# Router of an encoder kernel: expert 0's rows made ahead of the lo parts of all rows, and logits that wait for each group of four products

## Chip, cores and metric

The kernel runs on one core of one Trainium2 chip. The metric is device microseconds (us) of one execution; lower is better. The time before is the median of three runs. One further execution was profiled; all rows of the trace come from that one.

## What is computed

Two encoder layers over 256 positions of width 1024, all in float32. Layer 0 is attention (GQA and latent attention), a dense SwiGLU and a gated embedding. Layer 1 is dilated attention, a mixture of experts (the best 2 of 8 SwiGLU experts for each row) and again a gated embedding. The change lies where the mixture begins. Cut to that, the reference is

```python
a = rms_norm(h, ffn_pre_g[i])
logits = jnp.einsum('nd,de->ne', af, w_router, preferred_element_type=jnp.float32)
top_logits, top_idx = lax.top_k(logits, TOP_K)
gates = jax.nn.softmax(top_logits, axis=-1)
...
def expert_block(args):
    xb, e = args
    return (jax.nn.silu(xb @ w_gate[e]) * (xb @ w_up[e])) @ w_down[e]
```

## The kernel before

Rows stand on 128 partitions as T = 2 tiles (t), columns as KD = 8 groups of 128 (k). A float32 product is made of three fast ones: each operand is split into a rounded hi part and a lo part (the difference), and `mm3` (lines 1394 to 1396) issues hi by lo, hi by hi and lo by hi. hi parts are copies by ScalarE (ACT), through `upper` (line 608) or, for weights, `chunk_hi` (392); lo parts are subtractions by VectorE (DVE), through `lower` (933) or `chunk_lo` (399). Weights come in chunks of up to 128x2048 numbers: SyncE (SP) issues one load each (line 380) into 5 raw buffers, ACT and DVE split them into 4 pairs of buffers, and TensorE (PE) uses them in the order of the list. Load n waits until chunk n - 5 is split, and the hi part of chunk n until PE has used chunk n - 4. `ahead(n)` splits all chunks up to n that this engine has not split yet; chunks that are past are not touched again.

Every engine has its own program, written out in order; semaphores join them. Around the change the programs run as follows, C_MOE being the first chunk of expert 0:

- DVE, before the router: `ahead(C_MOE + 1)`, the residual sum (`post`), then `pre(4)`. There it scales the rows (line 939) and, as PE's transposes of them come, multiplies each of four groups by the gain (line 952, signal `xp_ok`); group q = 2 t + half holds four k of one row tile. These products are kept in `xr`. ACT makes their hi parts (608). The lo parts are handed back as a function `rest(q)` (933), to be run later. They are read by an expert that takes more than 128 rows and works on all rows.
- PE: the transposes (line 1388, in all 16), then one wait for all four groups, then the router's logits: 16 matmuls of 128x128 by 128x8 in float32 (line 1374, seen as 32 passes in the trace).
- DVE: the two largest logits of each row and their weights (1196 to 1218), PE the places of the rows (10 passes), DVE the one-hot selection for expert 0 (`select(0)`, line 1237) and the places as integers (`places()`, 1253).
- PE: one register load, then `gather(6)`: 16 matmuls (32 passes, line 1374) that collect the rows of expert 0, half 0 of the columns first; then seven register loads and a branch for each expert, and then the first matmul of expert 0. That waits for the lo part of half 0 alone (`moe_rows_split`).
- POOL (GpSimd): with the places it sends all rows to DRAM in four indirect transfers (line 591), waits for them and for the four lo parts of `rest`, and loads the rows of expert 1 over `xr` (line 598).
- DVE: the four `rest(q)`, then for each half of expert 0's rows `gathered` (the gain, line 1260) and, after ACT's hi part (608), `gathered_lo` (933), then `ahead(C_MOE + LEAD)` with LEAD = 3: chunks C_MOE + 2 and C_MOE + 3. Then register loads, and the experts one after the other.
- ACT: a table load, the register loads, `gathered_hi(0)`, and `ahead(C_MOE + LEAD)`.

In this execution expert 0 takes the short form (at most 128 rows, 42 chunks); one later expert takes all rows.

Of the kernel before, what the change touches and what calls it, by code (L numbers as in the profile page):

```python
# [52 lines left out]
C_MOE = C_DOUT + N_DOUT  # L53
# [29 lines left out]
def hybrid_encoder(nc, x, p, mix_pre_g, mix_post_g, ffn_pre_g, ffn_post_g, ple_w_proj, ple_gate_norm_g,  # L83
# [4 lines left out]
    with ctx:  # L88
# [3 lines left out]
        def sem(name):  # L92
            return ctx.enter_context(nc.semaphore(name))
# [157 lines left out]
        xp_ok = sem("xp_ok")  # L251
# [214 lines left out]
        def of(x, n):  # L466
            return x.unsqueeze(2).to_broadcast([P, x.shape[1], n])
# [454 lines left out]
        def _(dve):  # L922
# [7 lines left out]
            ahead = Ahead(chunk_lo, dve)  # L930

            def lower(out, whole, hi, ok):
                dve.tensor_tensor(out, whole, hi.bitcast(F32), ALU.subtract).then_inc(ok, 1)  # L933

            def pre(i, between=lambda: None):
                kind, l = PRE[i]
                for t in range(T if i in SCALED else 0):
                    dve.wait_ge(rstd_ok, 2 * SCALED.index(i) + t + 1)
                    dve.tensor_scalar(xn[:, t, :], h[:, t, :], rstd[:, t:t + 1], None, ALU.mult).then_inc(xn_ok, 1)
                between()  # L940

                def rest(q):
                    t, half = divmod(q, 2)
                    dve.wait_ge(xh_ok, 4 * i + q + 1)
                    at = (slice(None), slice(4 * half, 4 * half + 4), slice(t * P, (t + 1) * P))
                    lower(xTl[at], product(i, q), xTh[at], xT_ok)

                for q in range(4):
                    t, half = divmod(q, 2)
                    dve.wait_ge(xn_tr, 4 * i + q + 1)  # L950
                    a = GAIN[kind] + KD * l + 4 * half
                    dve.tensor_tensor(product(i, q), bank(PRE_BANK[i] + q).rearrange("p (k n) -> p k n", k=4),  # L952
                                      of(gT[:, a:a + 4], P), ALU.mult).then_inc(xp_ok, 1)
                    if q and i != 4:
                        rest(q - 1)
                if i == 4:
                    return rest
                rest(3)
# [11 lines left out]
            def rotate(out, rows_, cos, sin, half, a, b):  # L970

                dve.tensor_tensor(a, rows_, cos, ALU.mult)
                lo, hi = slice(0, half), slice(half, 2 * half)
                dve.tensor_tensor(b[..., lo], rows_[..., hi], sin[..., lo], ALU.mult)
                link(dve.tensor_tensor(b[..., hi], rows_[..., lo], sin[..., hi], ALU.mult))
                return dve.tensor_tensor(out, a, b, ALU.add)
# [85 lines left out]
            for i in range(2):  # L1062
# [3 lines left out]
                for t in range(T):  # L1066
                    for f in range(2):
                        q = dve.tensor_tensor(rv[:, t, :, f, :], axS[:, t, :, f, :], gv[:, :, 1 - f, :], ALU.mult)
# [44 lines left out]
            for t in range(T):  # L1113
                q = dve.tensor_reduce(hss[:, t, 0:10], sq[:, t, :].rearrange("p (h n) -> p h n", h=10), AX_X, ALU.add)
# [5 lines left out]
            for t in range(T):  # L1120
                a3 = sa[:, t, 0:NKV * HD].rearrange("p (h n) -> p h n", h=NKV)
                for u in range(2):
                    q = dve.tensor_tensor(kr[:, t, :, u, :], a3, of(hrs[:, t, NQ:NQ + NKV], HD), ALU.mult)
# [3 lines left out]
            for k, factor in ((0, GQA_SCALE), (1, -GQA_SCALE)):  # L1127
                q = dve.tensor_scalar(hq[:, k, :, :], hrs[:, :, 0:NQ].rearrange("p t h -> p h t"), factor, None, ALU.mult)
# [40 lines left out]
            for c in range(9):  # L1169
                g, kind = divmod(c, 3)  # L1170
                ahead(C_QKV + 2 * c + 1 + LEAD)
                if kind < 2:
# [3 lines left out]
                    q = rotate(rw, rw, dC, dS, 8, da, db)  # L1176
# [8 lines left out]
            rest = pre(4)  # L1185
# [54 lines left out]
            def places():  # L1240
                own, base = (table(n).rearrange("p (t n) -> p t n", t=T) for n in ("own", "base"))
                many_ = full[:, :].unsqueeze(1).to_broadcast([P, T, NE])
                link(dve.tensor_tensor(R(0), own, posm[:, :, :], ALU.subtract))
                link(dve.tensor_tensor(R(0), R(0), many_, ALU.mult))
                link(dve.tensor_tensor(R(0), R(0), posm[:, :, :], ALU.add))
                link(dve.tensor_tensor(R(0), R(0), base, ALU.add))
                for i, onehot in enumerate((2, 5)):
                    q = dve.tensor_tensor(R(7 + i), R(0), R(onehot), ALU.mult)
                link(q)
                for i in range(2):  # L1250
                    q = dve.tensor_reduce(place[:, T * i:T * (i + 1)], R(7 + i), AX_X, ALU.add)
                link(q)
                dve.tensor_copy(placei[:, :], place[:, :]).then_inc(place_ok, 1)

            def gathered(e, b0, halves=(0, 1)):
                for half in halves:
                    dve.wait_ge(moe_gather_mm, 2 * e + half + 1)
                    at_least(dve, moe_rows_split, 2 * e)
                    a = GAIN["ffn"] + KD + 4 * half
                    dve.tensor_tensor(xgp[:, 4 * half:4 * half + 4, :], bank(b0 + half).rearrange("p (k n) -> p k n", k=4),  # L1260
                                      of(gT[:, a:a + 4], P), ALU.mult).then_inc(moe_rows_ok, 1)

            def gathered_lo(e, halves=(0, 1)):
                for half in halves:
                    dve.wait_ge(moe_rows_hi, 2 * e + half + 1)
                    at = (slice(None), slice(4 * half, 4 * half + 4), slice(None))
                    lower(xgl[at], xgp[at], xgh[at], moe_rows_split)
# [75 lines left out]

            select(0)
            places()
            for q in range(4):
                rest(q)
            for half in range(2):
                gathered(0, 6, (half,))
                gathered_lo(0, (half,))  # L1350
            ahead(C_MOE + LEAD)
            many = [dve.value_load(fulli[0:1, e:e + 1]) for e in range(NE)]
            for e in range(NE):
# [18 lines left out]
        def _(pe):  # L1372
            def mm(out_, lhsT, rhs, start, stop):
                return pe.matmul(out_, lhsT, rhs, start=start, stop=stop)  # L1374
# [16 lines left out]
            def mm3(out_, lhsT, rhs, start, stop):  # L1391

                (lh, ll), (rh, rl) = lhsT, rhs
                pe.matmul(out_, lh, rl, start=start, stop=False, skip_group_check=True)  # L1394
                pe.matmul(out_, lh, rh, start=False, stop=False, skip_group_check=True)  # L1395
                return pe.matmul(out_, ll, rh, start=False, stop=stop, skip_group_check=True)  # L1396

            def at(parts, *index):
                return tuple(x[(slice(None),) + index] for x in parts)
# [156 lines left out]
            for t in range(T):  # L1556
                pe.wait_ge(zl_ok, t + 1)
                for k in range(3):
                    q = pe.transpose(ps[:, 6 + t, k * P:(k + 1) * P], zl[:, t, k * P:(k + 1) * P], ident)
# [9 lines left out]
            for c in range(4):  # L1569
                q = pe.transpose(ps[:, 0, c * P:(c + 1) * P], qr[:, 0, c * P:(c + 1) * P], ident)  # L1570
            q.then_inc(qk_tr, 1)
            for j in range(NKV):
                for t in range(T):
                    q = pe.transpose(ps[:, 2, (T * j + t) * P:(T * j + t + 1) * P], kr[:, t, j, :, :].rearrange("p u n -> p (u n)"), ident)
            q.then_inc(qk_tr, 1)
            pe.wait_ge(qk_ok, 1)
            for c in range(4):
                q = pe.transpose(ps[:, 1, c * P:(c + 1) * P], qr[:, 1, c * P:(c + 1) * P], ident)
# [38 lines left out]
            for c in range(9):  # L1617
                g, kind = divmod(c, 3)
                for half in range(2):
                    n = C_QKV + 2 * c + half  # L1620
                    w = chunk(pe, n, 4, FC)
                    for t in range(T):
# [4 lines left out]
                        for k in range(4):  # L1627
                            q = mm3(ps[:, 2 * (c % 2) + t, :], at(xT, 4 * half + k, slice(t * P, (t + 1) * P)),
                                    at(w, k, slice(0, FC)), half == 0 and k == 0, half == 1 and k == 3)
# [3 lines left out]
                if c and (c - 1) % 3 < 2:  # L1633
                    qi = 2 * ((c - 1) // 3) + (c - 1) % 3
                    pe.wait_ge(dil_rotated, qi + 1)
                    for t in range(T):
                        if qi >= 2:
                            pe.wait_ge(dil_T_ok, 2 * qi - 3 + t)
                        for k in range(4):
                            a = (qi % 2) * 512 + k * P  # L1640
                            q = pe.transpose(ps[:, 4 + 2 * (qi % 2) + t, k * P:(k + 1) * P], xn[:, t, a:a + P], ident)
# [6 lines left out]
                rows_by(C_DOUT + a, 2, D, HALVES, 4, lhs_of(2 * a), a == 0, a == N_DOUT - 1, y_ok if a == N_DOUT - 1 else None)  # L1648
            pre(4)

            pe.wait_ge(xp_ok, 4 * 4 + 4)
            pe.wait_ge(wr_in, 16)
            for t in range(T):
                for k in range(KD):
                    q = mm(ps[:, 4, t * NE:(t + 1) * NE], xr[:, k, t * P:(t + 1) * P], wr[:, k, :], k == 0, k == KD - 1)
            q.then_inc(logits_mm, 1)
            pe.wait_ge(chosen_ok, 1)
# [193 lines left out]
```

## Time and profile before

| what | value |
|---|---|
| median of 3 runs | 1776.52 us |
| the runs | 1774.86, 1776.52, 1776.69 us |
| profiled execution, its own time | 1772.77 us |
| its span, first to last instruction | 1770.5 us |
| mean granted clock of TensorE | 0.979 |
| PE busy | 1684.2 us, 95% of the span |
| DVE, ACT busy | 1225.3 us, 1044.4 us |

The span is the time from the first to the last instruction of the profiled execution; its time is 2.27 us longer. Busy shares are means over the span and say little of one stage. The granted clock is a fraction of 2.4 GHz: 1.00 is 2.4 GHz and 0.50 is 1.2 GHz.

### The profile page before, as it was taken

The page shows a single profiled execution, that of the slowest core. Times are in us where ns is not written, and L with a number is a line of the kernel's source. Part 1 is how long each engine was busy: PE and PEld are TensorE (multiplying, and loading weights), DVE is VectorE, ACT ScalarE, POOL GpSimd, SP SyncE. Part 2 cuts the span into 40 slices and gives each one's busy share as a digit, 9 for nine tenths or more (in the row PEclk, how much of TensorE's full clock was granted, in tenths as well). Part 3 has the DMA queues.
Part 4 walks back from the last instruction along what each step waited for, and adds up shares of the span by engine and source line. Part 5 has one row for each costly group of instructions (what it writes and reads, how often), then busy time and mean ns, then how long its engine had stood idle before and what let it go on. Part 6 is the DMA issues. An engine that isn't in the chain of part 4 may idle for free.

```text
span 1770.5 us, 21476 instructions
## 1 busy us (share of the span) xinstructions
PE 1684.2 (95%) x8903; PEld 1429.8 (81%) x8903; DVE 1225.3 (69%) x989; ACT 1044.4 (59%) x930; POOL 36.8 (2%) x48
## 2 busy tenths in 40 slices
PE   6889999998999799999999999999999999999986
PEld 6658999986887678878888999998888888887865
DVE  4746545455655488888888644445888888888884
ACT  4636443345444367777777544434777777776763
POOL 0200000000000010000000000000000000002000
PEclk9989999998999899999999999999999999999998
DMA  7624555552661189999999855556999999999960
GB/s 271 258 78 179 187 176 185 191 190 95 214 200 50 47 322 381 356 379 382 362 393 379 288 190 190 181 182 221 356 371 364 393 363 378 382 356 391 394 254 25
DMA packets 190484, 467.16 MB, mean 264 GB/s; under 512 B 7566, under 2 KB 7616, under 8 KB 190368
## 3 DMA queue, kind: packets, MB, share of 16 engines
q1 hardware_dynamic: 183472, 440.62, 69.3%
q0 software_dynamic: 5680, 20.75, 3.1%
q10 hardware_dynamic: 1216, 4.21, 0.6%
q8 instruction: 77, 1.26, 0.3%
q14 instruction: 39, 0.32, 0.0%
HBM read 449.82 MB, written 15.73 MB: 263 GB/s over the span
## 4 chain that ended last, share of the span: by engine, by line
PE 88%; DVE 6%; ACT 3%; DMA 2%; issue 1%; POOL 0%; ACTq 0%; DVEq 0%; POOLq 0%
PE ps L1394 27%; PE ps L1396 27%; PE ps L1395 27%; PE ps L1374 4%; DVE wlo L399 2%; PE ps L1696 1%; ACT whi L392 1%; PE ps L1455 1%; DVE xn L965 1%; DVE h L967 1%; DMA raw<-in_moe_w_gate 1%; DMA raw<-in_moe_w_down 1%; DVE xTl L933 1%; DVE arena L952 0%; ACT arena L608 0%
## 5 line engine op out<-in xcount | busy, mean ns | idle before, releaser
L399 DVE TENSOR_TENSOR wlo<-raw,whi 128x2048 fp32r<-128x2048 f32 (+1 forms) x422 | 955.2, 2269 | 396.9 <-ACT whi L392 395.6
L392 ACT ACTIVATE whi<-raw 128x2048 fp32r<-128x2048 f32 (+1 forms) x422 | 798.9, 1898 | 398.6 <-PE ps L1396 368.0
L1394 PE MATMUL ps<-wlo,fr_arena 128*128 128x512 f32 (+1 forms) x1428 | 565.7, 396 | 13.3 <-DVE fr_arena L933 12.0
L1396 PE MATMUL ps<-whi,fr_arena 128*128 128x512 f32 (+1 forms) x1428 | 561.3, 393 | 0.0
L1395 PE MATMUL ps<-whi,fr_arena 128*128 128x512 f32 (+1 forms) x1428 | 558.4, 391 | 0.0
L1394 PEld LDWEIGHTS ps<-wlo,fr_arena 128*128 128x128 f32 x1428 | 269.2, 189 | 71.2 <-DVE wlo L399 6.1
L1396 PEld LDWEIGHTS ps<-whi,fr_arena 128*128 128x128 f32 x1428 | 269.1, 188 | 58.7
L1395 PEld LDWEIGHTS ps<-whi,fr_arena 128*128 128x128 f32 x1428 | 269.4, 189 | 57.0
L1394 PE MATMUL ps<-xTl,whi 128*128 128x256 f32 x896 | 254.6, 284 | 3.4 <-DVE xTl L933 3.3
L1396 PE MATMUL ps<-xTh,wlo 128*128 128x256 f32 x896 | 254.4, 284 | 0.0
L1395 PE MATMUL ps<-xTh,whi 128*128 128x256 f32 x896 | 254.3, 284 | 0.0
L1394 PEld LDWEIGHTS ps<-xTl,whi 128*128 128x128 f32 x896 | 170.5, 190 | 4.5 <-DVE xTl L933 3.5
L1395 PEld LDWEIGHTS ps<-xTh,whi 128*128 128x128 f32 x896 | 170.6, 190 | 0.4
L1396 PEld LDWEIGHTS ps<-xTh,wlo 128*128 128x128 f32 x896 | 170.6, 190 | 0.0
L1394 PE MATMUL ps<-wlo,xTh 128*128 128x512 f32 (+2 forms) x304 | 119.6, 393 | 10.6 <-DVE xTl L933 5.4
L1396 PE MATMUL ps<-whi,xTl 128*128 128x512 f32 (+2 forms) x304 | 118.4, 389 | 0.0
L1395 PE MATMUL ps<-whi,xTh 128*128 128x512 f32 (+2 forms) x304 | 118.2, 389 | 0.0
L1394 PEld LDWEIGHTS ps<-wlo,xTh 128*128 128x128 f32 x304 | 58.7, 193 | 23.4 <-DVE wlo L399 5.5
L608 ACT ACTIVATE fr_arena<-arena 128x512 fp32r<-128x512 f32 (+1 forms) x46 | 28.5, 629 | 72.0 <-DVE arena L1042 55.0
L1396 PEld LDWEIGHTS ps<-whi,xTl 128*128 128x128 f32 x304 | 58.5, 193 | 11.4
L1395 PEld LDWEIGHTS ps<-whi,xTh 128*128 128x128 f32 x304 | 58.7, 193 | 10.9
L852 ACT ACTIVATE arena<-ps 128x512 f32<-128x512 f32 x49 | 29.3, 599 | 34.7 <-PE ps L1396 34.6
(193 smaller groups left out, 875.4 us busy)
## 6 DMA issues: line engine op xcount, KB each, us to landing
raw<-in_moe_w_gate SPq DMA_DIRECT2D x112, 1024.0 KB, 6.8
raw<-in_moe_w_up SPq DMA_DIRECT2D x112, 1024.0 KB, 7.3
raw<-in_moe_w_down SPq DMA_DIRECT2D x112, 1024.0 KB, 6.8
raw<-in_dil_w_qkv SPq DMA_DIRECT2D x18, 1024.0 KB, 5.1
raw<-in_ffn_w_gate SPq DMA_DIRECT2D x14, 1024.0 KB, 5.1
raw<-in_ffn_w_up SPq DMA_DIRECT2D x14, 1024.0 KB, 5.1
raw<-in_ffn_w_down SPq DMA_DIRECT2D x14, 1024.0 KB, 4.9
raw<-in_ple_w_gate SPq DMA_DIRECT2D x8, 1024.0 KB, 5.8
```

The costliest lines, as they stand in the source:

```text
L392: act.activation(whi[:, n % SPLIT, 0:w], raw[:, n % RAW, 0:w], ACT.Copy).then_inc(whi_ok, 1)
L399: dve.tensor_tensor(wlo[:, n % SPLIT, 0:w], raw[:, n % RAW, 0:w], whi[:, n % SPLIT, 0:w].bitcast(F32), ALU.subtract).then_inc(split_ok, 1)
L608: return act.activation(out, in_, ACT.Copy, scale=scale)
L852: act.activation(msg, bank(0), ACT.Silu).then_inc(moe_silu, 1)
L933: dve.tensor_tensor(out, whole, hi.bitcast(F32), ALU.subtract).then_inc(ok, 1)
L965: link(dve.tensor_tensor(xn[:, t, :], y(t), gb[:, g, :], ALU.mult))
L967: dve.scalar_tensor_tensor(out=h[:, t, :], in0=xn[:, t, :], scalar=prstd[:, t:t + 1], in1=h[:, t, :], op0=ALU.mult, op1=ALU.add).then_inc( ...
L1374: return pe.matmul(out_, lhsT, rhs, start=start, stop=stop)
L1394: pe.matmul(out_, lh, rl, start=start, stop=False, skip_group_check=True)
L1395: pe.matmul(out_, lh, rh, start=False, stop=False, skip_group_check=True)
L1396: return pe.matmul(out_, ll, rh, start=False, stop=stop, skip_group_check=True)
L1455: q = pe.transpose(ps[:, T_BANK[u % 2], to * P:(to + 1) * P], probs(u)[:, a * P:(a + 1) * P], ident)
```

## The change

On DVE the four `rest(q)` move behind the rows of expert 0, hi parts awaited and lo parts included, with a call `ahead(C_MOE)` in front of them. On PE the one wait for all four groups of products becomes four waits, one in front of each group of four matmuls of the logits.

```diff
             select(0)
             places()
-            for q in range(4):
-                rest(q)
             for half in range(2):
                 gathered(0, 6, (half,))
                 gathered_lo(0, (half,))
+            ahead(C_MOE)
+            for q in range(4):
+                rest(q)
             ahead(C_MOE + LEAD)
```

```diff
             pre(4)
 
-            pe.wait_ge(xp_ok, 4 * 4 + 4)
             pe.wait_ge(wr_in, 16)
             for t in range(T):
                 for k in range(KD):
+                    if k % 4 == 0:
+                        pe.wait_ge(xp_ok, 4 * 4 + 2 * t + k // 4 + 1)
                     q = mm(ps[:, 4, t * NE:(t + 1) * NE], xr[:, k, t * P:(t + 1) * P], wr[:, k, :], k == 0, k == KD - 1)
```

## Rows read from the trace of the kernel before

**Rows 1.** The page's first part: engine, busy us, share of the span, instructions.

```profile
PE 1684.2 (95%) x8903; PEld 1429.8 (81%) x8903; DVE 1225.3 (69%) x989; ACT 1044.4 (59%) x930; POOL 36.8 (2%) x48
```

**Rows 2.** Windows: stretch, its length, busy us of each engine, granted clock, DMA share, GB/s.

```profile
606.50:613.55 7.05, 7.00 (x32) 6.90 (x32) 0.00 (x0) 0.63 (x1) 0.00 (x0) 0.50 0.01 2
620.10:625.50 5.40, 5.32 (x32) 5.16 (x32) 4.53 (x14) 0.63 (x1) 3.16 (x3) 0.70 0.29 118
628.16:750.00 121.84, 121.84 (x550) 100.00 (x551) 107.63 (x61) 90.70 (x62) 1.14 (x2) 1.00 0.99 366
```

**Rows 3.** Timeline of PE, router: start, duration, line, what, [idle before <- releaser].

```profile
603.78 1.97 PE L1388 MATMUL ps<-tab,xn 128*128 128x128 f32 x8 [0.72 <-DVE xn L939]
606.54 7.00 PE L1374 MATMUL ps<-wr,arena 128*128 128x8 f32 x32 [0.78 <-DVE arena L952]
616.36 2.30 PE L1374 MATMUL ps<-rt,arena 128*128 128x8 f32 x10 [2.83 <-DVE rt L1210]
620.14 5.32 PE L1374 MATMUL ps<-arena,xn 128*128 128x128 f32 x32 [1.48 <-DVE arena L1237]
628.16 0.47 PE L1394 MATMUL ps<-wlo,fr_arena 128*128 128x512 f32 x1 [2.70 <-DVE fr_arena L933]
```

**Rows 4.** Timeline of DVE, router: products, lo parts of all rows, expert 0's rows, weights.

```profile
603.64 1.98 DVE L952 TENSOR_TENSOR arena<-ps,gT 128x512 f32<-128x512 f32 x3
605.79 0.69 DVE L952 TENSOR_TENSOR arena<-ps,gT 128x512 f32<-128x512 f32 x1 [0.16 <-PE ps L1388]
...
621.34 2.49 DVE L933 TENSOR_TENSOR xTl<-arena,xTh 128x512 fp32r<-128x512 f32 x4
623.75 0.68 DVE L1260 TENSOR_TENSOR arena<-ps,gT 128x512 f32<-128x512 f32 x1
625.12 0.69 DVE L933 TENSOR_TENSOR fr_arena<-arena,fr_arena 128x512 fp32r<-128x512 f32 x1 [0.70 <-ACT fr_arena L608]
625.73 0.68 DVE L1260 TENSOR_TENSOR arena<-ps,gT 128x512 f32<-128x512 f32 x1
627.11 0.69 DVE L933 TENSOR_TENSOR fr_arena<-arena,fr_arena 128x512 fp32r<-128x512 f32 x1 [0.69 <-ACT fr_arena L608]
628.92 2.29 DVE L399 TENSOR_TENSOR wlo<-raw,whi 128x2048 fp32r<-128x2048 f32 x1 [1.11 <-ACT whi L392]
```

**Rows 5.** Timeline of PE's weight loads: gather's first 16, all 32, expert 0's first.

```profile
620.11 3.37 PEld L1374 LDWEIGHTS ps<-arena,xn 128*128 128x128 f32 x16 [1.55 <-DVE arena L1237]
...
620.11 5.16 PEld L1374 LDWEIGHTS ps<-arena,xn 128*128 128x128 f32 x32 [1.55 <-DVE arena L1237]
...
628.13 0.19 PEld L1394 LDWEIGHTS ps<-wlo,fr_arena 128*128 128x128 f32 x1 [2.86 <-issue]
```

**Rows 6.** Timelines of ACT (weights), POOL and SP behind the router.

```profile
626.99 3.71 ACT L392 ACTIVATE whi<-raw 128x2048 fp32r<-128x2048 f32 x2
...
630.32 0.57 POOL L598 DMA_DIRECT2D arena<-x_rows  x1 [3.09 <-DMA x_rows<-xn,placei]
...
631.24 0.37 SPq L380 DMA_DIRECT2D raw<-in_moe_w_up  x1
```

**Rows 7.** Fine windows, columns as in rows 2: clock in the gather and near 1231.

```profile
623.00:623.25 0.25, 0.25 (x3) 0.25 (x2) 0.25 (x2) 0.00 (x0) 0.00 (x0) 0.50 0.00 0
623.25:623.50 0.25, 0.25 (x4) 0.25 (x3) 0.25 (x1) 0.00 (x0) 0.25 (x1) 0.89 0.00 0
...
1231.00:1231.50 0.50, 0.50 (x1) 0.46 (x2) 0.48 (x1) 0.50 (x1) 0.00 (x0) 0.50 1.01 283
...
1234.00:1234.50 0.50, 0.50 (x3) 0.37 (x3) 0.50 (x1) 0.00 (x0) 0.00 (x0) 0.71 0.99 401
```

**Rows 8.** Chain that ended last: start, us, what; one matmul at each clock.

```profile
629.32 0.23 PE ps L1395
...
1232.18 0.43 PE ps L1396
```

**Rows 9.** Timeline of PE: three waits between and within later experts.

```profile
1230.98 0.77 PE L1394 MATMUL ps<-wlo,fr_arena 128*128 128x512 f32 x1 [2.40 <-DVE fr_arena L933]
...
1634.58 0.47 PE L1394 MATMUL ps<-wlo,fr_arena 128*128 128x512 f32 x1 [2.65 <-DVE fr_arena L933]
...
1704.81 0.44 PE L1696 MATMUL ps<-tab,arena 128*128 128x128 f32 x2 [0.90 <-DVE arena L1299]
```

## Prediction, made before the change was run

> **What bounds the kernel now.** I read the page's first part first: TensorE is busy for 95% of the span [rows 1]. That is a mean, so next come the windows by stage [rows 2]. From 628.16 to 750 PE is busy for all of the 121.84 us at full clock, with the weight stream beside it at a DMA share of 0.99: in the experts PE sets the pace. The change touches only what lies in front of that, some 24 us between PE's transposes of the rows and expert 0's first matmul at 628.16. There the chain hands over from engine to engine, so each stage has to be read by the wait that ends last.
>
> The timeline of PE [rows 3] shows five stages: transposes (to 603.78 + 1.97 = 605.75), logits from 606.54 for 7.00 us, places, gather from 620.14 for 5.32 us, expert 0. Each bracket is a wait. Two matter here: 0.78 us in front of the logits, ended by DVE's products of line 952, and 2.70 us in front of expert 0. The timeline of DVE [rows 4] shows who fills the same time: three products done by 603.64 + 1.98 = 605.62 and the fourth from 605.79 to 606.48; the four lo parts from 621.34 to 623.83; then for each half of expert 0's rows a product, a wait for ACT's hi part and a lo part, the second ending at 627.11 + 0.69 = 627.80.
>
> **The logits, wait by wait.** The first two groups need the first two products, which end by about 605, before the transposes do. PE runs in order, so the logits can start when the transposes end: 605.75 plus the 0.06 that lies between the fourth product's end (606.48) and the first matmul now (606.54). That is 605.81, or **0.73 us earlier**. The third group comes after half of 7.00 us, at 609.3; its product is ready at 605.62, the fourth at 606.48. So the three later waits find their signal set, and they hold up nothing that is queued behind them on PE. What such a passed wait costs no row shows. From below it is nothing; from above I take the whole time of the one handover that the rows show, with a wait that is really waited for, 0.06 us, three times: 0.2 us. I take nothing, as the passes behind are 0.22 us apart (7.00 / 32) and the sequencer can pass a wait beside one.
>
> All that follows hangs on the logits: the choice, the places, the selection on DVE, the gather. All of it moves by 0.73 us, and so do POOL's indirect transfers, which wait for the places.
>
> **Expert 0's rows ahead of the lo parts.** What the four lo parts delay now is little. The sixteenth weight load of the gather ends at 620.11 + 3.37 = 623.48 [rows 5]; its matmul ends a little later, so half 0 can't be read much before 623.55. DVE begins to read it at 623.75 now. Taking the lo parts away gains at most 0.2 us; from there each half takes its 1.98 us (623.75 to 625.73) as before. The second half then ends at 627.80 - 0.73 - 0.20 = 626.87, the first at about 624.9.
>
> Whether PE gains these 0.2 us depends on what ends its wait of 2.70 us. The program asks for the lo part of half 0 alone, which ends at 625.12 + 0.69 = 625.81 now. PE starts 2.35 us later than that, and the weight load of expert 0's first matmul shows 2.86 us of idle time with no semaphore behind it ("issue", [rows 5]). In the program seven register loads and a branch stand there. I read the wait as PE's own work behind the gather, although the timeline names the DVE (a last event by time, and 0.36 us from it to the matmul is long against 0.06). So the early rows are worth **nothing at PE**; bounds: 0.2 us gained if it is the second lo part that PE waits for after all, no loss, as both lo parts end ahead of PE's new start at 628.16 - 0.73 = 627.43.
>
> **The clock in the gather.** The granted clock rose from 1.2 to 2.4 GHz just at the sixteenth load [rows 7], 3.2 us after the gather began. A load takes 3.37 / 16 = 0.211 us before and (5.16 - 3.37) / 16 = 0.112 us after. If the rise moves with the gather, its end moves by all of 0.73. If the rise stays where it was, near 623.37, then (623.37 - 619.38) / 0.211 = 18.9 loads run before it, the other 13.1 take 1.47 us, and the gather ends at 624.84 in place of 625.27: 0.43 us earlier. I take 0.73, since nothing in the rows ties the rise to the old time, and keep 0.43 as the lower end.
>
> The clock also holds the one rule that would make much more of this change. The row shows 7.00 us of logits without a gap, all at 0.50 [rows 2, 3]: matmuls of this kind did not bring the clock up. The Trainium skill (TensorE: Matmul & The Clock Gate, What's actually happening) says that the throttled clock is the default and that sustained activity of PE releases it. By that, closing the gap in front of the logits joins them to the transposes and could raise the clock within them; by the row it does not, and the sum stays at 0.73. It is priced below as a rival.
>
> **What is moved back.** The four lo parts (2.49 us of DVE) now stand between the second half's lo part and the weights of chunks C_MOE + 2 and + 3. They start at about 626.9 and end at 629.4. Behind them in DVE's queue wait the two weight subtractions, DVE's register loads and the rest of expert 0. The first subtraction starts at 628.92 now, held by ACT's hi part (626.99, two in 3.71 us [rows 6]); that comes 0.9 us earlier, so DVE's queue rules and the first ends at 629.4 + 2.29 = 631.7 in place of 631.2. PE asks for it after two chunks of 12 matmuls at 0.23 us [rows 8], 5.5 us behind 627.43, at 632.9. The cover is 1.2 us; the second ends at 633.9 against 635.7. If the cover were gone, PE would wait for each us by which it is missed. SP's next load, which waits for that subtraction (631.24 now), goes out 0.5 us later; it is for chunk C_MOE + 7, which PE reaches 19 us later. POOL's load over `xr` (630.32 now) waits for the scattered rows, at about 629.6 with the shift, and now also for lo parts that end at 629.4: covered by 0.2 us, and its reader comes late in expert 0. The call `ahead(C_MOE)` splits nothing, as `ahead(C_MOE + 1)` has run before: it costs nothing.
>
> **Sum.** 0.73 + 0 + 0 = 0.73 us less: the profiled execution's 1772.77 us (span 1770.5 and 2.27 around it) would be 1772.0. That execution lies 3.75 us under the median; I carry the difference over: 1776.52 - 0.73 = **1775.8 us**. Bounds of the gain: 0.43 - 0.2 = 0.2 and 0.73 + 0.2 = 0.9. A measurement of this kernel can tell about 0.2%, 3.55 us; this is far below it.
>
> **Rivals.**
>
> *The weight stream takes it back.* The stream runs at a DMA share of 0.99 in expert 0; if it sets the pace, PE's earlier start ends in a wait and the load that goes out 0.5 us later is added: 0 to 0.5 us slower, 1776.5 to 1777.0. For it: the share. Against it: PE without a gap from 628.16 to 750 [rows 2].
>
> *The clock comes up late or falls.* Place: the gather and expert 0's first chunks. It decides if the clock is still at 1.2 GHz when the sixteenth load ends, or falls in PE's 2.70 us of idle time. Both have a price in the rows. A gather wholly at 1.2 GHz takes 32 x 0.211 = 6.75 in place of 5.16, 1.6 us more. At 1230.98 PE came out of a wait of 2.40 us [rows 9] into matmuls of 0.43 in place of 0.23 us [rows 8], until 1234.3 [rows 7]: 3.3 us at half speed, 1.65 lost. Both less the gain: 1.6 + 1.65 - 0.73 = 2.5 us slower, 1779.0; the late rise alone 0.9 slower, 1777.4. For it: the rise came just at the sixteenth load. Against it: a start that is 0.73 us earlier gives no reason for a later rise.
>
> *The logits speed up,* by the mechanism named above: all 32 passes at 0.112 in place of 0.22 us save 3.4 us more, together 4.2: 1772.4. Against it: the whole 7.00 us at 0.50.
>
> *A later wait vanishes.* In the last expert PE waits for 2.65 and for 0.90 us [rows 9]. If the shift changes how transfers meet there, up to 3.55 + 0.73 = 4.3 us go: 1772.2. Against it: loads are called by splits, so they move with PE.
>
> That the change does not do what it says can only be so for `ahead(C_MOE)`, which does nothing.
>
> **How the numbers follow.** Chances: forecast 0.71, stream 0.12, clock 0.10, logits 0.04, later wait 0.03. Forecast and stream hold 0.83 of it. The executions shown differ by more than the effect: three runs from 1774.86 to 1776.69 and the profiled one at 1772.77. Lowest of these four plus a little (a median is not its lowest run): I set the low end at 1773.2; the high end at 1777.8 takes in the stream's 1777.0 and the late rise's 1777.4. Faster by over 0.2%: the logits and the later wait, 0.07. Slower by over 0.2%: half of the clock's chance, where its 2.5 us meet the spread of the runs, 0.05. The rest, 0.88, is no difference that can be told.
>
> **What would show it.** Right: the idle time in front of the logits near 0.06 us in place of 0.78; expert 0's first product in front of DVE's four lo parts of 2.49 us; DVE idle for about 1.4 us in front of it, waiting for the gather; PE's wait in front of expert 0 still about 2.7 us behind the gather; no wait of PE at its third chunk. Wrong: PE's start follows the second lo part (then the early rows count); a wait on line 399 at chunk C_MOE + 2; a granted clock above 0.50 in the logits, or below 1.00 in expert 0's first chunks. A total off by more than 3.5 us would mean that something far from the router moved.

## The result and the profile after

The changed kernel takes 1771.33 us (median of 17 runs, 1768.97 to 1776.46); the kernel before takes 1775.19 us in the same comparison (17 runs, 1773.47 to 1778.69). The ratio is 0.998 with a 95% interval of 0.9974 to 0.9987: faster by 3.6 us, between 2.3 and 4.6. The forecast was 0.73 us, with 1773.2 as its low end. The profiled execution took 1770.68 us, with a span of 1768.5 us.

The timeline of PE of the changed kernel answers to [rows 3]. Lines behind the added ones are one or two higher: 1388 is 1389 here, 1374 is 1375, 1394 is 1395.

```profile
604.29 3.64 PE L1389 MATMUL ps<-tab,xn 128*128 128x128 f32 x16 [4.45 <-DVE xn L939]
607.77 3.87 PE L1375 MATMUL ps<-wr,arena 128*128 128x8 f32 x32
614.46 2.30 PE L1375 MATMUL ps<-rt,arena 128*128 128x8 f32 x10 [2.82 <-DVE rt L1210]
618.25 5.24 PE L1375 MATMUL ps<-arena,xn 128*128 128x128 f32 x32 [1.49 <-DVE arena L1237]
626.28 0.47 PE L1395 MATMUL ps<-wlo,fr_arena 128*128 128x512 f32 x1 [2.79 <-DVE fr_arena L933]
```

The second row has no bracket: the idle time in front of the logits is gone. But the logits themselves take 3.87 in place of 7.00 us, which the prediction did not have. The wait in front of expert 0 is what it was, 2.79 us.

DVE's timeline of the changed kernel, in the same stretch as the second part of [rows 4]:

```profile
621.74 0.69 DVE L1260 TENSOR_TENSOR arena<-ps,gT 128x512 f32<-128x512 f32 x1 [2.21 <-PE ps L1375]
623.13 0.69 DVE L933 TENSOR_TENSOR fr_arena<-arena,fr_arena 128x512 fp32r<-128x512 f32 x1 [0.70 <-ACT fr_arena L608]
623.74 0.68 DVE L1260 TENSOR_TENSOR arena<-ps,gT 128x512 f32<-128x512 f32 x1
625.12 0.69 DVE L933 TENSOR_TENSOR fr_arena<-arena,fr_arena 128x512 fp32r<-128x512 f32 x1 [0.69 <-ACT fr_arena L608]
625.73 2.49 DVE L933 TENSOR_TENSOR xTl<-arena,xTh 128x512 fp32r<-128x512 f32 x4
628.13 11.09 DVE L399 TENSOR_TENSOR wlo<-raw,whi 128x2048 fp32r<-128x2048 f32 x5
```

The four lo parts of all rows (2.49 us) now stand behind expert 0's rows; DVE waits 2.21 us for the gather where it worked on them before; and PE starts expert 0 only 2.5 us after the first lo part that it needs (623.82 to 626.28).

Windows of the changed kernel, columns as in [rows 2], cut where the granted clock changes:

```profile
599.85:604.29 4.44, 0.00 (x0) 0.00 (x0) 4.25 (x4) 3.83 (x9) 0.42 (x1) 0.99 0.00 0
604.29:607.60 3.31, 3.31 (x15) 3.01 (x16) 2.23 (x4) 1.83 (x6) 0.12 (x1) 0.50 0.40 158
607.60:611.00 3.40, 3.40 (x33) 3.40 (x31) 1.07 (x2) 1.62 (x3) 0.00 (x0) 1.00 0.02 5
611.00:618.25 7.25, 2.94 (x14) 2.79 (x14) 4.49 (x28) 1.49 (x2) 0.00 (x0) 0.50 0.00 0
621.25:623.50 2.25, 2.24 (x20) 2.05 (x19) 1.06 (x2) 0.63 (x1) 1.88 (x2) 1.00 0.86 344
```

Here is the speed of the logits. Behind 4.44 us of idle time the clock fell to 1.2 GHz just as the transposes began. These ran for 3.31 us without a gap, and the clock rose as they ended. The logits had 2.4 GHz from 607.60 to 611.00; then the clock fell, though PE had no gap, and only the last few passes ran slowly. In the one profile of the kernel before the clock had fallen 0.9 us into the transposes, which began at 601.92, and stayed at 1.2 GHz through all logits [rows 2]. A window of that profile holds the fall:

```profile
602.72:602.97 0.25, 0.25 (x3) 0.05 (x1) 0.00 (x0) 0.20 (x1) 0.00 (x0) 0.71 0.12 33
```

So the first question is whether the change did that, or whether the two profiles caught different executions.

### The profile page after: what moved, and what is told of

It is laid out like the page before. It is cut to its first block, busy times and chain, and to the rows that moved or that the text cites. A ratio compares the mean times of both kernels' runs of the same rounds, so it can differ in the third digit from the quotient of the medians.

```text
span 1768.5 us, 21476 instructions
## 1 busy us (share of the span) xinstructions
PE 1682.6 (95%) x8903; PEld 1427.3 (81%) x8903; DVE 1225.0 (69%) x989; ACT 1044.7 (59%) x930; POOL 35.9 (2%) x48
## 4 chain that ended last, share of the span: by engine, by line
PE 89%; DVE 5%; ACT 3%; DMA 2%; issue 1%; POOL 0%; ACTq 0%; DVEq 0%; POOLq 0%
PE ps L1395 27%; PE ps L1397 27%; PE ps L1396 27%; PE ps L1375 4%; DVE wlo L399 2%; PE ps L1698 1%; ACT whi L392 1%; PE ps L1456 1%; DVE xn L965 1%; DMA raw<-in_moe_w_gate 1%; DVE h L967 1%; DMA raw<-in_moe_w_down 1%; ACT arena L608 0%; PE ps L1389 0%; DVE xTl L933 0%
```

## Experiments

### The two parts of the change, and both kernels again

The waits alone:

```diff
-            pe.wait_ge(xp_ok, 4 * 4 + 4)
             pe.wait_ge(wr_in, 16)
             ...
+                    if k % 4 == 0:
+                        pe.wait_ge(xp_ok, 4 * 4 + 2 * t + k // 4 + 1)
```

> Only the four waits of the logits; the lo parts stay in front of expert 0's rows. Queue theory (each part is worth the wait that it takes away): the idle time in front of the logits goes, 0.73 us, and nothing else; time 0.7 us under before. Clock theory (joined to the transposes, the logits run in part at 2.4 GHz, as in the profile of the changed kernel, 3.87 us in place of 7.00): about 3 us or more under before, most of the change's 3.9, and the logits' 32 passes in this profile between 3.7 and 6 us. Distant theory (the gain comes from outside the router, by where code and transfers fall): no fixed relation to the router, expert 0's first matmul is 0.7 us earlier against the end of the attention's last matmul and the rest of the difference lies elsewhere.

The order of DVE's work alone:

```diff
-            for q in range(4):
-                rest(q)
             for half in range(2):
                 gathered(0, 6, (half,))
                 gathered_lo(0, (half,))
+            for q in range(4):
+                rest(q)
             ahead(C_MOE + LEAD)
```

> Only the lo parts of all rows behind expert 0's rows; the logits wait for all four groups as before. Queue theory: 0 to 0.2 us under before, not to be told from it. Clock theory: the same, as nothing of PE's work in front of the gather moves. A third theory (PE's start of expert 0 follows the lo parts of its rows, and the lo parts of all rows cost the chain their 2.5 us in executions where the gather is quick): 1 to 2.5 us under before.

Both kernels unchanged:

> The changed kernel once more, for a second profile. Clock theory: logits again well under 7.00 us, granted clock above 0.50 in them. If the first profile was a lucky phase of the clock, the logits take 7.0 us here at 0.50, while the time stays some 3.9 us under before. Queue theory: time 0.7 to 0.9 under before.

> The kernel before against itself, for a second profile and for the spread of the comparison: ratio 1.000 within 0.0007. Clock theory: logits 7.0 us at 0.50 again. If the clock's phase alone decides, the logits here may be as short as 4 to 5 us.

| kernel | median us | ratio to before | 95% interval |
|---|---|---|---|
| the waits alone | 1771.86 | 0.998 | 0.9971 to 0.9989 |
| the rows alone | 1774.95 | 1.000 | 0.9991 to 1.0009 |
| the change again | 1772.24 | 0.9984 | 0.9975 to 0.9993 |
| before again | 1775.27 | 0.9999 | 0.999 to 1.0008 |

Here and below, a ratio is to executions of the kernel before in the same comparison; the comparisons ran on different chips, so medians of different sections are not compared. As far as the intervals tell, the whole gain is that of the waits. The rows alone can't be told from nothing, as forecast. Their profile shows why; first its PE rows:

```profile
608.18 4.91 PE L1374 MATMUL ps<-wr,arena 128*128 128x8 f32 x32 [0.78 <-DVE arena L952]
...
619.71 5.92 PE L1374 MATMUL ps<-arena,xn 128*128 128x128 f32 x32 [1.49 <-DVE arena L1237]
628.34 0.47 PE L1394 MATMUL ps<-wlo,fr_arena 128*128 128x512 f32 x1 [2.70 <-DVE fr_arena L933]
```

and DVE's:

```profile
624.89 0.69 DVE L933 TENSOR_TENSOR fr_arena<-arena,fr_arena 128x512 fp32r<-128x512 f32 x1 [0.70 <-ACT fr_arena L608]
...
627.67 2.49 DVE L933 TENSOR_TENSOR xTl<-arena,xTh 128x512 fp32r<-128x512 f32 x4
```

PE's first lo part was ready at 625.58 (624.89 + 0.69), and PE came at 628.34. What comes early for an engine that is not there yet is worth nothing.

Now the clock. The second profile of the kernel before, PE's timeline:

```profile
604.89 3.65 PE L1388 MATMUL ps<-tab,xn 128*128 128x128 f32 x16 [4.45 <-DVE xn L939]
609.33 4.93 PE L1374 MATMUL ps<-wr,arena 128*128 128x8 f32 x32 [0.79 <-DVE arena L952]
```

and its windows:

```profile
604.89:608.20 3.31, 3.31 (x15) 3.01 (x16) 2.23 (x4) 1.83 (x6) 0.12 (x1) 0.50 0.46 158
608.20:611.60 3.40, 2.62 (x24) 2.38 (x22) 1.07 (x2) 1.63 (x3) 0.00 (x0) 1.00 0.02 5
611.60:614.30 2.70, 2.65 (x14) 2.56 (x13) 0.01 (x1) 0.00 (x0) 0.00 (x0) 0.51 0.00 0
```

The clock rises at the transposes' end in the kernel before too. The forecast rested on an execution in which it did not. Of all 18 profiles of this study 15 have the rise there; the first profile of before and the one of the change again are two of the other three. The latter, PE's timeline:

```profile
607.48 6.83 PE L1375 MATMUL ps<-wr,arena 128*128 128x8 f32 x32
```

and a window over its transposes and logits together, 10.46 us of PE's work without a gap, all of it at 0.50:

```profile
603.85:614.31 10.46, 10.46 (x48) 10.06 (x48) 3.33 (x5) 3.45 (x8) 0.11 (x1) 0.50 0.16 52
```

So the transposes alone do not settle whether the clock rises; what does is not shown.

Where the clock does rise, an earlier start counts about twice. The stretch at 2.4 GHz begins at the transposes' end (608.20 to 611.60 here, 607.60 to 611.00 in the changed kernel) and does not wait for the logits. Before, 1.13 us of it pass (608.20 to 609.33) until the logits start, and they take 4.93 us; in the changed kernel 0.17 us pass (607.60 to 607.77), and they take 3.87, as with the waits alone. PE's timeline of the waits alone:

```profile
608.42 3.87 PE L1374 MATMUL ps<-wr,arena 128*128 128x8 f32 x32
...
626.72 0.47 PE L1394 MATMUL ps<-wlo,fr_arena 128*128 128x512 f32 x1 [2.58 <-DVE fr_arena L933]
```

Counted from the end of the attention's last matmul (600.45 and 600.49), the logits start at 8.88 and 7.93 us and end at 13.81 and 11.80: 0.95 us earlier at the start, 2.01 at the end.

### Is it the gap or the start?

Four transposes more, into a free bank, fill the gap of the kernel before without an earlier start:

```diff
             pre(4)
 
+            for k in range(4):
+                pe.transpose(ps[:, 6, k * P:(k + 1) * P], xn[:, 1, k * P:(k + 1) * P], ident)
             pe.wait_ge(xp_ok, 4 * 4 + 4)
```

> The kernel before, with four more 128x128 transposes of rows already there, into a free PSUM bank, between the sixteen transposes and the wait for all four products: the idle time of 0.78 us is filled, the logits start as late as before. Start theory (what counts is how much of the logits lies in the stretch at 2.4 GHz that follows the transposes, so only an earlier start helps): time as before or up to 0.5 us over it, logits as in the kernel before (7.0 us, or 4.9 us where the clock rose ahead of them). Gap theory (an idle PE in front of the logits is what brings the clock down in them): the gain comes without the earlier start, logits near 3.9 us, time 2 to 3 us under before.

1774.47 us, ratio 0.9994 (0.9985 to 1.0002). PE's timeline:

```profile
609.29 0.60 PE L1652 MATMUL ps<-tab,xn 128*128 128x128 f32 x4
610.24 4.91 PE L1374 MATMUL ps<-wr,arena 128*128 128x8 f32 x32 [0.35 <-DVE arena L952]
```

Most of the gap is filled, and the logits take 4.91 us as before. For the logits it is the start that counts, not the idle time as such.

### What holds PE in front of expert 0

Seven of PE's register loads move from behind the gather to the branch of the expert that each is for:

```diff
             gather(6)
-            many += [pe.value_load(fulli[0:1, e:e + 1]) for e in range(1, NE)]
             ...
                 choices.append(above)
+                if e:
+                    many.append(pe.value_load(fulli[0:1, e:e + 1]))
                 pe.br_cond(many[e] > 0, f"pe_full{e}", f"pe_plain{e}")
```

> The kernel before, with seven of PE's eight register loads moved from behind the gather to the branch of the expert that each belongs to. Sequencer theory (PE's loads and branch set expert 0's start, about 8.0 us after the gather's start in five of six profiles whatever the gather takes): PE starts at the lo part of half 0, some 2 to 2.5 us earlier, and the time falls by about as much, if the loads at the later branches hide in PE's queue. Lo-part theory (PE follows the second lo part): nothing changes; time within 0.5 us of before.

> Only the four waits of the logits, plus the late register loads. Sequencer theory: the two gains add up: 3.4 for the waits and 2 to 2.5 for the loads, 5 to 6 us under before. Lo-part theory: 3.4 us under before, as without the late loads.

On the kernel before this gives 1772.68 us, ratio 0.9986 (0.9978 to 0.9995). On the waits alone it gives 1769.58 us (6 runs, 1767.52 to 1770.85), ratio 0.9964 (0.9952 to 0.9976), the lowest of the study. It is faster than the kernel before; beside the change, 0.998 (0.9974 to 0.9987) in another comparison, the two intervals just meet, so that it beats the change too is likely but not shown. PE's timeline of before with late loads:

```profile
621.45 5.91 PE L1374 MATMUL ps<-arena,xn 128*128 128x128 f32 x32 [1.49 <-DVE arena L1237]
627.46 0.47 PE L1394 MATMUL ps<-wlo,fr_arena 128*128 128x512 f32 x1
```

and of the waits alone with late loads:

```profile
618.41 5.24 PE L1374 MATMUL ps<-arena,xn 128*128 128x128 f32 x32 [1.49 <-DVE arena L1237]
624.23 0.47 PE L1394 MATMUL ps<-wlo,fr_arena 128*128 128x512 f32 x1 [0.58 <-DVE fr_arena L933]
```

The wait of over 2 us is gone: PE starts when the gather or the first lo part is done. So the register loads held it, as read from the "issue" row [rows 5]. But not "behind the gather": with the loads in the old place PE's start comes 7.8 to 8.6 us after the gather's first matmul in all fourteen profiles that have them there, whether the gather takes 5.24 us (8.03) or 6.71 (8.27, the change again). The reading that fits is that PE's program runs ahead of the matmuls that it has handed out.

Does the change's order pay once PE comes early? The whole change with late loads, and that with the lo parts of all rows behind two more chunks:

> The whole change with the late register loads: PE starts expert 0 at its rows, with the lo parts of all rows directly behind them in front of the weights of chunks C_MOE + 2 and + 3. Stall theory (the moved lo parts now meet PE, as the cover of 1.2 us in the prediction is gone): PE waits 0.5 to 1.5 us for line 399 at the third or fourth chunk, and the time is 1 us or so over the 1769.6 of the waits alone with late loads. No-stall theory: as those, 5 us under before.

```diff
-            ahead(C_MOE)
-            for q in range(4):
-                rest(q)
             ahead(C_MOE + LEAD)
+            for q in range(4):
+                rest(q)
```

> The changed kernel with the late register loads, and the lo parts of all rows moved still further back, behind the weights of chunks C_MOE + 2 and + 3. Sequencer theory: the lo part of half 0 now ends PE's wait, so the early rows begin to count: as with the waits alone and late loads, or up to 0.3 us better, 5 to 6.5 us under before, and no wait of PE at its third chunk. Lo-part theory: 3.4 to 4 us under before. A stall theory (the weight subtractions are the next bound): a wait of PE at chunk C_MOE + 2 takes back 1 us or more.

They take 1771.2 us (ratio 0.9983, 0.9972 to 0.9994) and 1772.0 us (0.9981, 0.997 to 0.9992), so no gain over the waits alone with late loads is seen. Both stall, first the one, then the other, in PE's timeline:

```profile
631.52 0.50 PE L1395 MATMUL ps<-wlo,fr_arena 128*128 128x512 f32 x1 [0.76 <-DVE wlo L399]
```

```profile
636.76 0.51 PE L1394 MATMUL ps<-wlo,fr_arena 128*128 128x512 f32 x1 [0.97 <-DVE wlo L399]
```

The lo parts of all rows now meet PE: 0.76 us at its third chunk, 0.97 at its fifth. The first of the two stalls again, and for longer, in PE's timeline:

```profile
650.18 0.47 PE L1395 MATMUL ps<-wlo,fr_arena 128*128 128x512 f32 x1 [1.44 <-DVE fr_arena L933]
```

At the same place in the program the other waits 0.58 us and the waits alone with late loads 0.62, so an early PE meets DVE there with either order. Kept in front of expert 0's rows, where DVE waits for the gather anyway, the lo parts of all rows cost PE's start 0.1 us: it comes 5.82 us behind the gather's first matmul, and 5.73 with them moved back. The profile of the last version is the third in which the clock did not rise with the transposes, so its stages are not to be compared with the others.

### The logits' start in steps

The waits alone, with four or eight transposes in front of the logits:

```diff
             pre(4)
 
+            for k in range(8):
+                pe.transpose(ps[:, 6, k % 4 * P:(k % 4 + 1) * P], xn[:, 1, k * P:(k + 1) * P], ident)
             pe.wait_ge(wr_in, 16)
```

> Only the four waits of the logits, and four more 128x128 transposes into a free PSUM bank in front of the logits, so that these start some 0.5 us later than with the waits alone. Start theory (the gain is the earlier start of the logits and, where the clock has risen by then, more of them in the stretch at 2.4 GHz): logits end about 1 us later than with the waits alone in the clock phase seen most (11.8 us behind the attention's last matmul), so near 12.8; time 2 to 2.8 under before. Rest theory (part of the gain has another cause than the logits' start): less than 0.5 us lost against the waits alone.

> As the run before, with eight more transposes: the logits start about as late as in the kernel before, while each group still has its own wait. Start theory: logits end near 13.8 us behind the attention's last matmul in the phase seen most, as in the kernel before; time within 1 us of before. Rest theory: 1.3 us or more under before even so.

> Only the four waits once more, beside the two runs with transposes on the same chip: 2.5 to 4 us under before by both theories. The profile adds one more clock phase: logits end 11.8 us behind the attention's last matmul where the clock rose with the transposes' end, 14.9 where it did not.

| transposes added | logits end, us behind the attention | median us | ratio to before | 95% interval |
|---|---|---|---|---|
| 0 | 11.80 | 1771.81 | 0.9982 | 0.9973 to 0.9992 |
| 4 | 12.64 | 1773.96 | 0.9999 | 0.999 to 1.0008 |
| 8 | 13.47 | 1776.16 | 1.0016 | 1.0007 to 1.0025 |

The end of the logits moves as the start theory said, 0.84 us for each four. The times move by more, and miss what either theory expected: four transposes take back the whole gain, eight make the kernel slower than before although its logits still end 0.3 us earlier. The profile of four can't show why, as it is the lowest of its eleven runs (1770.57 us beside a median of 1773.96). The profile of eight shows one price that comes on top, in its windows:

```profile
623.85:627.25 3.40, 1.41 (x12) 1.25 (x12) 1.95 (x3) 1.70 (x3) 1.93 (x2) 0.99 0.79 312
627.25:630.75 3.50, 3.50 (x9) 2.73 (x10) 2.39 (x3) 3.01 (x2) 0.57 (x1) 0.52 0.41 157
```

The clock fell as expert 0 began, behind PE's wait: 3.5 us at half speed (0.52), some 1.7 us lost. That is the mechanism of the prediction's slower rival, seen in this one profile of the 18.

### Where the last microsecond lies

The waits are worth about 3 us in the comparisons, and 2 us of that lies in the router. Four more single executions, for their profiles:

> The kernel before, for its profile alone. Clock theory of the rest: about 12 us at 1.2 GHz behind expert 0's start (three to four falls near 627 to 632, 1230, 1634 and 1730), and some 1144 us from that start to the end. Other cause: the same time to the end whatever the clock.

> Only the four waits, for its profile alone. Clock theory of the rest: about 8 us at 1.2 GHz behind expert 0's start, one fall fewer than in the kernel before, and some 1143 us from that start to the end. Other cause: about 1143 us too, but with as much time at 1.2 GHz as before.

> As the first profile of the kernel before in this series: about 12 us at 1.2 GHz and some 1144 us behind expert 0's start by the clock theory.

> As the first profile of the four waits in this series: about 8 us at 1.2 GHz and some 1143 us behind expert 0's start by the clock theory.

With them there are six profiles of kernels whose logits start late (before four times, rows alone, filled gap) and six with the waits (the change twice, the waits alone four times). Means, in us, the stages being cut at the end of the attention's last matmul and at expert 0's first:

| stage | late start | waits | difference |
|---|---|---|---|
| start to the attention's end | 599.99 | 600.07 | +0.08 |
| to expert 0's first matmul | 28.94 | 26.92 | -2.02 |
| to the end | 1143.80 | 1142.99 | -0.81 |
| span | 1772.73 | 1769.98 | -2.75 |
| at 1.2 GHz behind expert 0's first matmul | 11.3 | 7.4 | -3.9 |

The last row is summed over windows of 2 us, up to where the rows at 1.2 GHz are the idle end of the span, as (1 - granted clock) x 2 x length. The second pair shows how it comes about. Windows of the kernel before:

```profile
1231.00:1238.00 7.00, 6.31 (x21) 5.07 (x22) 3.48 (x3) 3.84 (x3) 0.00 (x0) 0.76 0.90 294
1634.00:1640.00 6.00, 4.34 (x12) 3.50 (x13) 6.00 (x5) 3.20 (x2) 0.00 (x0) 0.72 1.05 391
1734.00:1742.00 8.00, 6.21 (x20) 4.93 (x21) 6.27 (x10) 6.63 (x10) 0.00 (x0) 0.57 0.00 0
```

and of the waits alone at the same places in the program:

```profile
1229.00:1236.00 7.00, 5.62 (x25) 4.65 (x26) 4.15 (x4) 4.80 (x5) 0.00 (x0) 1.00 0.87 283
1631.00:1637.00 6.00, 4.27 (x19) 3.55 (x20) 6.00 (x5) 4.40 (x3) 0.00 (x0) 1.00 1.06 391
1732.00:1740.00 8.00, 6.86 (x23) 5.53 (x24) 5.18 (x6) 5.34 (x8) 0.00 (x0) 0.79 0.00 0
```

PE has a wait of over 2 us at each of the first two places in both kernels. In the one the clock falls there and some matmuls run at half speed; in the other it stays up. By profile, the time behind expert 0's start goes with it: in the late-start group 1142.3 and 1143.3 us with 6.8 us at 1.2 GHz, 1144.0 to 1144.5 with 13.6; with the waits 1142.2 and 1142.5 with 3.4, 1142.7 with 6.8, and 1143.0 to 1144.5 with 10.2. That fits the 0.8 us. It is not shown that the earlier start is the cause: nothing was run that holds the clock up at those places, and twelve profiles are few.

Every execution has its mean granted clock on record, and this tests the share with more of them. With (1 - mean clock) x 2 x span as the time at 1.2 GHz, 55 executions with the late start on one chip (the kernel before and the rows alone) spent 80.3 us on the mean, and 22 with the waits on the same chip 74.5: 5.8 us less, with a standard error of 1.6. The router itself holds 3.4 us of that where the clock rises with the transposes (17.1 us from the attention's end to expert 0's first matmul in the second profile of before, 13.7 with the waits alone). About 2.4 us are left for all other stages, not 3.9. By the ratio in the table, 0.8 us for 3.9, they are worth some 0.5 us, an estimate. So the clock in later waits carries a part of the rest, and probably a smaller one than the twelve profiles say.

## Why the prediction was wrong

- **What bounds, and the chain through the router:** right. The gain starts in front of the logits, and all that follows in the router moves with them.
- **The logits, wait by wait: the term of 0.73 us was mis-sized; this is the step that failed.** It took the start of the logits as 605.75 + 0.06. They start 0.16 us ahead of the transposes' modelled end (607.77 against 604.29 + 3.64 = 607.93), since matmuls follow each other without the handover: 0.95 us in place of 0.73. And it took the logits' 7.00 us at 1.2 GHz as given. In 15 of 18 profiles the clock rises with the end of the transposes, and there the 0.95 us at the start become 2.01 at the logits' end. Where it does not rise, the gain at their end is 16.07 - 14.91 = 1.16 us (the first profile of before and the change again). So the same term measured 1.2 to 2.0 us in the router.
- **The added waits cost nothing:** as far as can be seen; the 32 passes take 6.83 us at 1.2 GHz with four waits, 7.00 with one.
- **Expert 0's rows, worth nothing at PE:** right, 1.000 for them alone, and the reading of the 2.70 us as PE's own register loads was right too. Their anchor was not: the start follows the gather's start, not its end. So the question of how the clock lies in the gather, which gave the lower bound of 0.43 us, hardly mattered: a gather longer by 1.47 us moved the start by 0.24 (5.24 and 6.71, 8.03 and 8.27 us).
- **What is moved back is covered:** right for the change (no wait of PE in its chunks); with late loads the cover of 1.2 us is gone and PE waits 0.76 us.
- **The rule on the clock, as the rival drew on it.** In 15 of 18 profiles the clock rose as the transposes ended, 3.31 us of them in the changed kernel. So far the trace agrees with the rule named in the prediction (the Trainium skill, TensorE: Matmul & The Clock Gate, What's actually happening). In the change again, 10.46 us of transposes and logits without a gap did not bring the clock up, and in the profile after it fell at 611.00 within logits that had no gap. So it is not the logits, joined to the transposes, that raise it. The rival's size came near all the same: it priced them at 32 x 0.112 = 3.6 us, and they took 3.87. But the clock rises there with or without the change, and the change only moves the logits into that stretch: of the 3.13 us from 7.00 to 3.87, 2.07 lie between two profiles of the kernel before (7.00 and 4.93), and 1.06 are the change's.
- **Clock rival on the slower side, weight stream, later wait:** the stream took nothing back in expert 0, which runs without a gap at PE in the profile after. The next wait for weights is longer there (1.45 us at 758.66, 0.66 at 759.66 in the first profile of before), but 0.58 to 0.95 us in the other ten of the twelve profiles, in both groups alike. The later waits remain (2.85 us at 1632.55). What changed there with the profiles is the clock.
- **The range.** Its low end came from the spread of single executions, not from a bound on the mis-sized term. A bound from the other clock level (7.00 us of logits at 0.112 us a pass) stood in the prediction, as a rival with 4 chances in 100; one profile was taken for all executions. And 1.3 us of the distance between 1775.8 and 1771.33 are not the change's: the median of the kernel before, 1776.52 over three runs, is 1775.19 over seventeen.

Of the 3.6 us (2.3 to 4.6), 2.0 are found in the router. Another 0.8 lie behind it; some 0.5 of them fit the clock in later waits, by estimate, and are not shown to be caused by the change. The steps with added transposes say that the total does not follow the logits' end alone; why four cost 2 us is open.

## What to carry over

A profile is one execution: before a duration at 1.2 GHz goes into a sum, look at the granted clock in several profiles, or carry both levels as bounds. Here a stretch at 2.4 GHz began at the transposes' end and ran out whether or not the logits were in it, so that 0.95 us at their start became 2.01 at their end. Work made early is worth nothing until the engine that wants it is there: find out first what holds that engine, here seven register loads that could move to where they are used.

## What the runs showed of the hardware

- The clock did not rise in 7.00 us of logits without a gap [rows 2, 3], and in the profile after it fell within them, at 611.00, again without a gap. In the same profile it rose as 3.31 us of transposes ended; in the change again transposes and logits, 10.46 us without a gap, ran at 1.2 GHz throughout.
- With seven register loads and a branch behind the gather, expert 0's first matmul comes some 8 us after the gather's first, for a gather of 5.24 as of 6.71 us, as if PE's program ran ahead of its matmuls. At the experts' later branches the loads cost nothing that can be seen: the time fell by 2.2 us, about as much as PE's start of expert 0 moved (2.0 us, from 28.44 to 26.42 behind the attention in the profiles).
